# Column tiles take the halves of one block's columns; p and the constants go on ScalarE's queue

## The chip, the cores and the metric

The kernel runs on the eight cores of one Trainium2 chip. Each core holds one frame block of 64 tokens (three of the eight repeat another core's block), and each streams the whole set of weights for itself. The metric is device time in microseconds of the slowest core. Three runs of the kernel before gave 736.45, 737.21 and 739.7 us; the median is 737.21 us.

## The reference

One layer of a streaming encoder, in fp32, for 256 prompt frames and 64 sample frames of width 2048:

```python
n1 = rmsnorm(h, g_mix);  z = n1 @ w_in               # q | k | v | u | g_a | g_b
a = window_attention(q, k, v, ...) @ w_branch_a      # 16 heads of 64, window 128
d = pool_mix(u, ...) @ pool_group_w                  # 4 groups of 256
b = (d * pool_scale) @ w_branch_b
h = h + (sigmoid(g_a) * a + sigmoid(g_b) * b) @ w_out
h = h + square(relu(rmsnorm(h) @ w_up)) @ w_down     # 2048 -> 8192 -> 2048
gate = sigmoid(rmsnorm(h) @ w_ple_gate)
h = h + gate * rmsnorm(p @ w_ple_proj)               # p is 256 wide
y = rmsnorm(h, g_final)
```

Every product has 64 rows (tokens) per core against weights of 2048 columns and more, so there is little arithmetic per byte of weight.

## The kernel before

**The stream.** The host lays all weights out in the order of their use, as 128 partitions by 473,088 fp32 columns (242 MB). A *block* is 128 rows of a weight matrix by the columns of one *panel* (mostly 512 columns); a *slot* is 1024 columns of the stream, 512 KB; there are 462 slots. SyncE (SP) issues 158 loads (`load(n)`, L297 to L306), nearly all of three slots, into a ring of 27 slots (`RING`), each as soon as TensorE has counted the slots that stood there as `used`. Ahead of them SP issues the load of `p_raw` (L308), the per-layer embedding. ScalarE issues the small loads on its own queue: gains, the two halves of x, the constants (identity, distances, bands), the cache and the history.

**The products.** The stationary operand is 128 channels by 64 tokens of the activations, the moving one a block of weights. As 64 tokens fill only half of the array's columns, two matmuls run side by side in two column tiles (L388, L389): block k into partitions 0 to 63 of the PSUM bank `acc`, and block k + 1 into partitions 64 to 127. Each adds up half of the blocks, so the two halves of the bank have to be added at the end. Each matmul of fp32 stands in the records as two passes. KV and U (`WIDE`, L373) use 128 tokens and one tile.

**After a panel.** ScalarE copies the bank to `z`, 128 by 512 (L516). One slot later TensorE runs the *side job* of the panel (L460): for each 128 columns of z, a matmul with z as the stationary operand and `pair` as the moving one. `pair` is 128 by 64, two identities on top of each other, so this transposes the panel and adds its two halves at once. `pair` is made by GpSimd from the constants (L474). The result, channels by tokens, is taken up by ScalarE or VectorE for the next stage.

**What sets the order.** It is written out: `ORDER` lists the panels, from P (p @ w_ple_proj) over Q, KV, GA, U, GB, B, WA, WB, OUT, UP and DOWN to GATE; `JOBS_AFTER` says after which slot a side job stands. The last stage, GATE, has panels of 512, 512, 512, 256, 128 and 128 columns (GATE 0 to GATE 5).

## Time and profile before

| | |
|---|---|
| median of three runs | 737.21 us |
| the profiled execution's own time | 737.53 us |
| span of its slowest core (core 0) | 735.7 us |
| spans of the eight cores | 732.8 to 735.7 us |
| TensorE busy, core 0 | 556.9 us (76%), 2436 matmul passes |
| bytes moved by core 0's DMAs | 245.06 MB, mean 333 GB/s |
| mean granted clock, by core | 0.938 to 0.959 |

The slowest core decides the time. A busy share is an average over the span; what a stage waits for is read from its waits. The DMA slices show the mean busy share of the core's 16 DMA engines. TensorE's passes overlap, so the length of one is not the distance to the next: the distance between two starts is what one costs.

### The profile page before, as it was taken

The page shows a single profiled execution, that of the slowest core. Times are in us where ns is not written, and L with a number is a line of the kernel's source. Part 1 is how long each engine was busy: PE and PEld are TensorE (multiplying, and loading weights), DVE is VectorE, ACT ScalarE, POOL GpSimd, SP SyncE. Part 2 cuts the span into 40 slices and gives each one's busy share as a digit, 9 for nine tenths or more (in the row PEclk, how much of TensorE's full clock was granted, in tenths as well). Part 3 has the DMA queues.
Part 4 walks back from the last instruction along what each step waited for, and adds up shares of the span by engine and source line. Part 5 has one row for each costly group of instructions (what it writes and reads, how often), then busy time and mean ns, then how long its engine had stood idle before and what let it go on. Part 6 is the DMA issues. An engine that isn't in the chain of part 4 may idle for free.

```text
span 735.7 us, 5589 instructions; the slowest of 8 cores (732.8 to 735.7 us)
## 1 busy us (share of the span) xinstructions
PE 556.9 (76%) x2436; PEld 207.0 (28%) x2436; DVE 67.3 (9%) x156; ACT 71.0 (10%) x136; POOL 9.4 (1%) x14
## 2 busy tenths in 40 slices
PE   2599999998897867876767776667666776666876
PEld 0344444433333223222222222221121221211324
DVE  0421200000010112000000000000010000100214
ACT  1221311011010001000000000000000000000102
POOL 0020000000000000000000000000000000000001
PEclk9589999999899999999999999999999799999998
DMA  8999999999999999999999999999999999999993
GB/s 247 334 342 342 327 342 340 344 345 336 341 344 338 336 342 349 339 345 344 340 335 350 343 322 345 345 347 344 343 347 330 339 337 341 340 339 351 338 339 133
DMA packets 24072, 245.06 MB, mean 333 GB/s; under 512 B 2832, under 2 KB 2960, under 8 KB 4464
## 3 DMA queue, kind: packets, MB, share of 16 engines
q1 hardware_dynamic: 23184, 242.82, 96.9%
q10 hardware_dynamic: 864, 1.89, 0.9%
q8 instruction: 19, 0.31, 0.2%
q14 instruction: 5, 0.04, 0.0%
HBM read 243.85 MB, written 0.85 MB: 333 GB/s over the span
## 4 chain that ended last, share of the span: by engine, by line
DMA 70%; PE 28%; DVE 1%; issue 1%; ACT 0%; ACTq 0%; DVEq 0%; POOL 0%
DMA raw<-in_weights 67%; PE acc L388 17%; PE acc L373 6%; PE side L460 3%; DMA con<-in_consts 3%; PE side L438 1%; PE acc L389 0%; PE side L429 0%; ACT att L551 0%; ACT z L516 0%; PE side L444 0%; PE side L453 0%; PE side L411 0%; ACTq L573 0%; DVE att L632 0%
## 5 line engine op out<-in xcount | busy, mean ns | idle before, releaser
L388 PE MATMUL acc<-raw,hid 128*64 128x512 f32 x256 | 132.6, 661 | 59.9 <-DMA raw<-in_weights 59.8
L388 PE MATMUL acc<-raw,st_a 128*64 128x512 f32 x256 | 126.0, 623 | 55.0 <-DMA raw<-in_weights 52.6
L389 PE MATMUL acc<-raw,hid 128*64 128x512 f32 x256 | 132.7, 661 | 0.0
L389 PE MATMUL acc<-raw,st_a 128*64 128x512 f32 x256 | 126.2, 624 | 0.0
L388 PE MATMUL acc<-raw,x_st 128*64 128x512 f32 x160 | 78.5, 630 | 5.6 <-DMA raw<-in_weights 5.6
L389 PE MATMUL acc<-raw,x_st 128*64 128x512 f32 x160 | 78.5, 630 | 0.0
L388 PE MATMUL acc<-raw,st_b 128*64 128x512 f32 (+2 forms) x158 | 63.0, 534 | 19.3 <-DMA raw<-in_weights 19.0
L388 PEld LDWEIGHTS acc<-raw,hid 128*64 128x64 f32 x256 | 34.3, 147 | 153.2 <-DMA raw<-in_weights 93.1
L460 PEld LDWEIGHTS side<-pair,z 128*128 128x128 f32 x416 | 56.3, 209 | 56.0 <-issue 56.0
L460 PE MATMUL side<-pair,z 128*128 128x64 f32 x416 | 62.9, 299 | 10.7 <-POOL pair L474 8.7
L388 PEld LDWEIGHTS acc<-raw,st_a 128*64 128x64 f32 x256 | 31.5, 140 | 134.9 <-DMA raw<-in_weights 73.8
L389 PE MATMUL acc<-raw,st_b 128*64 128x512 f32 (+2 forms) x158 | 63.1, 535 | 0.0
L373 PE MATMUL acc<-raw,x_st 128*128 128x512 f32 x96 | 43.1, 598 | 0.0
L516 ACT ACTIVATE z<-acc,fac 128x512 f32<-128x512 f32 (+2 forms) x32 | 21.1, 660 | 225.5 <-PE acc L389 225.5
L516 ACT ACTIVATE z<-acc 128x512 f32<-128x512 f32 x22 | 13.1, 597 | 278.0 <-PE acc L389 278.0
L388 PEld LDWEIGHTS acc<-raw,st_b 128*64 128x64 f32 x158 | 19.2, 139 | 55.0 <-DMA raw<-in_weights 28.7
L389 PEld LDWEIGHTS acc<-raw,hid 128*64 128x64 f32 x256 | 34.3, 147 | 0.0
L388 PEld LDWEIGHTS acc<-raw,x_st 128*64 128x64 f32 x160 | 20.4, 141 | 45.7 <-issue 35.8
L389 PEld LDWEIGHTS acc<-raw,st_a 128*64 128x64 f32 x256 | 31.5, 140 | 0.0
L373 PEld LDWEIGHTS acc<-raw,x_st 128*128 128x128 f32 x96 | 17.6, 190 | 22.0 <-issue 22.0
L683 DVE TENSOR_TENSOR hid<-act_of 128x256 f32<-128x256 f32 x16 | 6.8, 425 | 185.2 <-ACT act_of L560 185.2
L388 PE MATMUL acc<-raw,b_st 128*64 128x512 f32 x32 | 18.2, 687 | 5.2 <-DMA raw<-in_weights 3.2
(113 smaller groups left out, 267.4 us busy)
## 6 DMA issues: line engine op xcount, KB each, us to landing
raw<-in_weights SPq DMA_DIRECT2D x151, 1536.0 KB, 38.1
raw<-in_weights SPq DMA_DIRECT2D x5, 512.0 KB, 35.0
raw<-in_weights SPq DMA_DIRECT2D x2, 1024.0 KB, 37.2
xt<-in_x ACTq DMA_DIRECT2D x2, 512.0 KB, 15.5
out_y<-sig SPq DMA_DIRECT2D x2, 256.0 KB, 2.1
con<-in_consts ACTq DMA_DIRECT2D x1, 256.0 KB, 23.2
out_kv_out<-kv ACTq DMA_DIRECT2D x1, 256.0 KB, 10.1
cached<-in_cache ACTq DMA_DIRECT2D x1, 128.0 KB, 26.7
```

The lines of the kernel that those rows point to most:

```text
L373: mm = nc.tensor.matmul(acc[n % ACCS][:, :], stationary(stage, j, k), w, start=k == 0, stop=k == depth - 1)
L388: nc.tensor.matmul(acc[n % ACCS][0:T, col:col + cols], stationary(stage, j, k), w, start=first, stop=last)
L389: mm = nc.tensor.matmul(acc[n % ACCS][T:P, col:col + cols], stationary(stage, j, k + 1), w2, start=first, stop=last)
L438: mm = nc.tensor.matmul(out[rows, i * KEYS:(i + 1) * KEYS], q[rows, c * T:(c + 1) * T], kt[rows, p * KEYS:(p + 1) * KEYS], start=True, sto ...
L460: mm = nc.tensor.matmul(out[:, c * T:(c + 1) * T], z_of(n)[:, c * P:(c + 1) * P], pair[:, :], start=job != LAST_GATE, stop=True)
L516: nc.scalar.activation(z_of(n)[:, 0:cols], acc[n % ACCS][:, 0:cols], ACT.Copy, scale=scale).then_inc(evacuated, 1)
L683: nc.vector.tensor_tensor(quad(hid, j), of, of, ALU.mult).then_inc(hid_ready, 1)
```

## The change

The two column tiles now take the two halves of the *same* block's columns: with a panel of 512 columns, tile 0 multiplies the block's first 256 columns and tile 1 the last 256, both with the same stationary operand (`halved`). The bank holds finished sums, in its two halves of the partitions, and is only half as wide. In the B stage each tile takes one group's 256 columns. ScalarE copies 128 by 256 instead of 128 by 512; the side job is then a plain transpose against the identity in the constants, two of 128 by 128 for a panel of 512 columns, and waits for the constants instead of for `pair`. The last two GATE panels (128 columns) and the `WIDE` stages are as before. The load of `p_raw` moves from SP's queue to the head of ScalarE's, the constants stand right behind it, ahead of the gains and x, and SP's first instruction is the first load of weights.

```diff
--- before.py
+++ after.py
@@ -116,6 +116,11 @@
 
 def columns(panel):
     return GATE_PANELS[panel[1]][1] if panel[0] == "GATE" else PANEL
+
+
+def halved(panel):
+
+    return panel[0] not in WIDE and columns(panel) > P
 
 
 def span(job):
@@ -305,10 +310,7 @@
                 nc.sync.dma_start(raw[:, begin % RING:begin % RING + end - begin],
                                   weights[u * P:(u + 1) * P, at:at + end - begin]).then_inc(raw_in[n % LOAD_SEMS], 16)
 
-            nc.sync.dma_start(p_raw[:, :], p_in).then_inc(p_loaded, 16)
-            load(0)
-            load(1)
-            for n in range(2, len(LOADS)):
+            for n in range(len(LOADS)):
                 load(n)
             for j, (first, end) in enumerate(Y_PARTS):
                 sp.wait_ge(y_done, j + 1)
@@ -364,12 +366,28 @@
                 while i < len(blocks):
                     stage, j, k, col, cols = blocks[i]
                     n, depth = ACC[stage, j], DEPTH[stage]
-                    if k % depth == 0 and col == 0 and n >= ACCS:
+                    if (k == 0 or stage == "B") and n >= ACCS:
                         pe.wait_ge(evacuated, n - ACCS + 1)
-                    side_by_side = stage not in WIDE
-                    need(*landing(load_with(at + (1 + side_by_side) * cols - 1)))
+                    taken_at_once = 4 if stage == "B" else 1 if stage in WIDE or halved((stage, j)) else 2
+                    need(*landing(load_with(at + taken_at_once * cols - 1)))
                     w = raw[:, at % RING:at % RING + cols]
-                    if not side_by_side:
+                    if stage == "B":
+
+                        for c in range(2):
+                            for rows, g in ((slice(0, T), 0), (slice(T, P), 1)):
+                                from_ = at % RING + (2 * g + c) * cols
+                                mm = nc.tensor.matmul(acc[n % ACCS][rows, 0:cols], stationary(stage, j, k + 2 * g + c),
+                                                      raw[:, from_:from_ + cols], start=c == 0, stop=c == 1)
+                        i, at = i + 4, at + 4 * cols
+                        continue
+                    if halved((stage, j)):
+
+                        for rows, half in ((slice(0, T), 0), (slice(T, P), cols // 2)):
+                            mm = nc.tensor.matmul(acc[n % ACCS][rows, 0:cols // 2], stationary(stage, j, k), w[:, half:half + cols // 2],
+                                                  start=k == 0, stop=k == depth - 1)
+                        i, at = i + 1, at + cols
+                        continue
+                    if stage in WIDE:
                         mm = nc.tensor.matmul(acc[n % ACCS][:, :], stationary(stage, j, k), w, start=k == 0, stop=k == depth - 1)
                         i, at = i + 1, at + cols
                         continue
@@ -456,6 +474,15 @@
                     n = ACC[job]
                     pe.wait_ge(evacuated, n + 1)
                     need(paired, 1)
+                    if halved(job):
+
+                        half = span(job)[1] // 2
+                        need(con_in, 16)
+                        for c in range(half):
+                            two = out[:, 0:2 * half * T].rearrange("p (r c t) -> p r c t", r=2, t=T)[:, :, c, :]
+                            mm = nc.tensor.transpose(two, z_of(n)[:, c * P:(c + 1) * P], const(C_IDENT, P))
+                        mm.then_inc(side_ready, 1)
+                        return
                     for c in range(span(job)[1]):
                         mm = nc.tensor.matmul(out[:, c * T:(c + 1) * T], z_of(n)[:, c * P:(c + 1) * P], pair[:, :],
                                               start=job != LAST_GATE, stop=True)
@@ -513,6 +540,7 @@
                     if n - ZS in last_job_of:
                         act.wait_ge(side_ready, last_job_of[n - ZS] + 1)
                     scale = fac[i][:, 0:1] if stage in FACTOR_OF else 1.0
+                    cols = cols // 2 if halved(panel) else cols
                     nc.scalar.activation(z_of(n)[:, 0:cols], acc[n % ACCS][:, 0:cols], ACT.Copy, scale=scale).then_inc(evacuated, 1)
 
             def consume(job):
@@ -567,11 +595,12 @@
                     if j == GATES - 1:
                         nc.scalar.activation(mx[:, 0:1], ones[:, 0:1], ACT.Sqrt)
 
+            nc.scalar.dma_start(p_raw[:, :], p_in).then_inc(p_loaded, 16)
+            nc.scalar.dma_start(con[:, :], consts).then_inc(con_in, 16)
             nc.scalar.dma_start(gain[:, :], gains_in).then_inc(gain_in, 16)
             for i in range(2):
                 n = KD * T
                 nc.scalar.dma_start(xt[:, i * n:(i + 1) * n], x[:, i * n:(i + 1) * n]).then_inc(x_in[i], 16)
-            nc.scalar.dma_start(con[:, :], consts).then_inc(con_in, 16)
             nc.scalar.dma_start(cached[0:T, :], cache).then_inc(cache_in, 16)
             act.wait_ge(zeroed, 1)
             nc.scalar.dma_start(before[T - HROWS:T, :], hist).then_inc(hist_in, 16)
```

How the instructions stand now, at three places. The first is TensorE's program from its start, before: `acc` is the bank of a panel's sums, `side` that of a side job, and the four panels of P have two blocks each.

```order
L388 MATMUL acc0<-raw,p_raw 64x512
L389 MATMUL acc0<-raw,p_raw 64x512
L388 MATMUL acc1<-raw,p_raw 64x512
L389 MATMUL acc1<-raw,p_raw 64x512
L460 MATMUL side0<-pair,z 128x64 x4
L388 MATMUL acc2<-raw,p_raw 64x512
L389 MATMUL acc2<-raw,p_raw 64x512
```

The same place now:

```order
L386 MATMUL acc0<-raw,p_raw 64x256 x4
L386 MATMUL acc1<-raw,p_raw 64x256 x4
L483 MATMUL side0<-con,z 128x2x64 x2
L386 MATMUL acc2<-raw,p_raw 64x256 x4
L483 MATMUL side1<-con,z 128x2x64 x2
```

A panel of two blocks has four matmuls of 256 columns in the place of two of 512, and a side job two transposes in the place of four matmuls. The second place is TensorE's program where GATE 3 ends and GATE 4 begins, before:

```order
L389 MATMUL acc2<-raw,st_b 64x256
L388 MATMUL acc3<-raw,st_b 64x128
L389 MATMUL acc3<-raw,st_b 64x128
...
L460 MATMUL side1<-pair,z 128x64 x2
L388 MATMUL acc3<-raw,st_b 64x128
```

And now:

```order
L386 MATMUL acc2<-raw,st_b 64x128 x24
L406 MATMUL acc3<-raw,st_b 64x128
L407 MATMUL acc3<-raw,st_b 64x128
...
L483 MATMUL side1<-con,z 128x128
L406 MATMUL acc3<-raw,st_b 64x128
```

GATE 3's side job stands where it stood, four pairs into GATE 4, with one transpose for two matmuls. The third place is the head of ScalarE's queue, before:

```order
L570 DMA gain<-in_gains_in 128x104
L573 DMA xt<-in_x 128x1024 x2
L574 DMA con<-in_consts 128x512
L575 DMA cached<-in_cache 64x512
L577 DMA before<-in_hist 16x1024
```

And now:

```order
L598 DMA p_raw<-in_p_in 128x128
L599 DMA con<-in_consts 128x512
L600 DMA gain<-in_gains_in 128x104
L603 DMA xt<-in_x 128x1024 x2
L604 DMA cached<-in_cache 64x512
L606 DMA before<-in_hist 16x1024
```

The halves of x stand behind three loads instead of one, and SP's queue has lost its first.

## Rows read from the trace of the kernel before

**Rows 1.** The page: head, engines busy, and the DMA's 40 slices in tenths

```profile
span 735.7 us, 5589 instructions; the slowest of 8 cores (732.8 to 735.7 us)
...
PE 556.9 (76%) x2436; PEld 207.0 (28%) x2436; DVE 67.3 (9%) x156; ACT 71.0 (10%) x136; POOL 9.4 (1%) x14
...
DMA  8999999999999999999999999999999999999993
```

**Rows 2.** The page: chain that ended last, by engine

```profile
DMA 70%; PE 28%; DVE 1%; issue 1%; ACT 0%; ACTq 0%; DVEq 0%; POOL 0%
```

**Rows 3.** Windows, core 0: columns named in the first line

```profile
core 0: us, PE busy (x) PEld busy (x) DVE busy (x) ACT busy (x) POOL busy (x), PEclk, DMA share, GB/s
...
3.00:12.00 9.00, 0.00 (x0) 0.00 (x0) 0.00 (x0) 1.28 (x1) 0.00 (x0) 1.00 0.87 205
...
14.00:20.00 6.00, 3.19 (x8) 0.47 (x4) 1.60 (x2) 1.50 (x3) 0.00 (x0) 1.00 1.02 399
...
60.00:190.00 130.00, 122.42 (x537) 51.18 (x537) 11.01 (x24) 20.49 (x46) 0.00 (x0) 0.97 1.00 340
...
500.00:700.00 200.00, 142.10 (x574) 43.66 (x576) 11.38 (x26) 6.67 (x12) 0.85 (x1) 0.92 1.00 341
```

**Rows 4.** The page: costliest groups, busy, mean ns and idle before

```profile
L388 PE MATMUL acc<-raw,hid 128*64 128x512 f32 x256 | 132.6, 661 | 59.9 <-DMA raw<-in_weights 59.8
...
L460 PE MATMUL side<-pair,z 128*128 128x64 f32 x416 | 62.9, 299 | 10.7 <-POOL pair L474 8.7
```

**Rows 5.** The page: DMA issues and queues

```profile
raw<-in_weights SPq DMA_DIRECT2D x151, 1536.0 KB, 38.1
...
q8 instruction: 19, 0.31, 0.2%
```

**Rows 6.** Timeline of core 0, 0 to 30 us: start, length, engine, line, idle

```profile
0.75 0.38 SPq L308 DMA_DIRECT2D p_raw<-in_p_in  x1
...
1.19 28.89 SPq L305 DMA_DIRECT2D raw<-in_weights  x10
...
13.51 1.11 PE L388 MATMUL acc<-raw,p_raw 128*64 128x512 f32 x1 [13.51 <-DMA raw<-in_weights]
...
25.41 0.32 POOL L474 TENSOR_TENSOR pair<-con 128x64 f32<-128x64 f32 x1 [23.72 <-DMA con<-in_consts]
...
25.87 1.94 PE L460 MATMUL side<-pair,z 128*128 128x64 f32 x8 [8.68 <-POOL pair L474]
```

**Rows 7.** Timeline of core 0's PE at 93 us: four transposes

```profile
93.10 0.60 PE L444 MATMUL side<-con,att 128*128 128x128 f32 x4
```

**Rows 8.** Timeline of core 0's PE near the end

```profile
718.51 1.08 PE L460 MATMUL side<-pair,z 128*128 128x64 f32 x8
...
719.88 0.38 PE L388 MATMUL acc<-raw,st_b 128*64 128x256 f32 x1
...
720.10 0.38 PE L388 MATMUL acc<-raw,st_b 128*64 128x256 f32 x1
...
723.58 0.66 PE L460 MATMUL side<-pair,z 128*128 128x64 f32 x4
...
726.43 0.32 PE L388 MATMUL acc<-raw,st_b 128*64 128x128 f32 x1
```

**Rows 9.** Windows, core 0, where its stream ends

```profile
724.00:726.00 2.00, 2.00 (x35) 1.83 (x33) 1.28 (x5) 0.64 (x2) 0.51 (x1) 1.00 0.12 45
...
725.60:725.80 0.20, 0.20 (x8) 0.20 (x6) 0.20 (x1) 0.08 (x1) 0.19 (x1) 1.00 0.05 20
```

**Rows 10.** Timeline of core 1's PE near its end

```profile
722.10 0.29 PE L388 MATMUL acc<-raw,st_b 128*64 128x128 f32 x1 [0.25 <-DMA raw<-in_weights]
```

**Rows 11.** Windows of core 5 (first) and core 6 after their streams

```profile
724.00:726.00 2.00, 2.00 (x27) 1.59 (x22) 0.80 (x4) 0.56 (x2) 0.33 (x1) 1.00 0.00 0
...
724.00:726.00 2.00, 2.00 (x17) 1.55 (x15) 0.21 (x1) 0.22 (x1) 0.00 (x0) 0.50 0.00 0
...
726.00:728.00 2.00, 2.00 (x18) 1.62 (x14) 0.91 (x5) 0.51 (x2) 0.33 (x1) 0.82 0.00 0
```

## The prediction, made before the changed kernel was run

> **What bounds the kernel now.** Four views, in this order. First the page's head [rows 1]: TensorE is busy 76% of the span, but the DMA engines show a 9 (90% or more) in all slices but the first and the last. Then the chain that ended last [rows 2]: 70% of it is DMA, 28% TensorE. Third the windows [rows 3]: from 60 to 190 us TensorE is busy 94% of the time and still working off a backlog, from 500 to 700 us 71%; the DMA share is 1.00 in both and the rate 340 and 341 GB/s. The rate does not depend on how busy TensorE is, nor on whether it lags. Fourth the groups [rows 4]: the first matmuls on `hid` stood idle 59.9 us, 59.8 of them for weights. So the weights' stream sets the time: 242 MB at 341 GB/s is 710 us, and what is left is the start (the first load is there at 13.5 us [rows 6]) and the tail after the last byte, some 10 us (735.7 less 725.8, where the stream's last packets still move [rows 9]). An edit changes the time only if it moves the stream's start, adds bytes to it, lowers its rate, or changes the tail.
>
> **The change, part by part.**
>
> *The products.* A slot is 1024 columns, two blocks of 512. Before, its work was two starts of a pair of 512-column passes (one in each column tile); now it is four starts of a pair of 256-column passes. GATE 3 shows that width already, one weight load per pass and tile as it will be everywhere: starts at 719.88 and 720.10, 0.22 us apart [rows 8]. A slot then costs 4 x 0.22 = 0.88 us; the stream brings one in 0.524 MB / 341 GB/s = 1.54 us. Cost zero, hidden by the waits for weights; without that cover it is still zero while the pace holds. The doubled weight loads lie under the passes in that same row.
>
> *The side jobs.* 51 of the 54 jobs over z lose four matmuls (eight passes, 1.08 us [rows 8]) for two transposes; four transposes took 0.60 us [rows 7], so two take about 0.35. That is 51 x 0.73 = 37 us of TensorE's time, and ScalarE's copies get narrower. All of it lies inside the waits for weights, so it is worth nothing until the stream has ended.
>
> *The start, TensorE.* Before, TensorE stood from 17 us until the constants had landed and `pair` was made (25.41 us), started the first side job at 25.87 [rows 6] and carried a backlog. Now the constants come with p, ahead of x. What is late next: x, behind 0.32 MB more of ScalarE's own queue (p and the constants), which delays the norm's sums that a job at slot 8 waits for. That queue brought its first 1.33 MB (gains, x, constants) by 25.41 us, so 0.32 MB are an estimated 6 us. TensorE then waits at slot 8 where it waited at slot 1 before; the ring holds 27 x 1.54 = 41 us, and the larger lag of before did not starve the stream from 60 to 190 us [rows 3]. Worth zero, both ways.
>
> *The start, SP.* SP's p load took 0.38 us and the weights' first issue came at 1.19 instead of 0.75 us [rows 6]. The stream starts 0.44 us earlier: -0.44 us. Bounds: 0 (if p's 64 KB and the constants only take the slots that are won) and -0.44.
>
> *More instructions to read.* Queue q8 read 19 pieces, 0.31 MB in all, 0.2% of 16 engines' time [rows 5]. Before there were 2436 passes, each with its weight load: 4872 instructions over 19 reads is 256 a read. Now: 872 blocks have four matmul instructions where two blocks shared two pairs, so +1744 passes; the side jobs lose 416 passes and get 103 transposes (one pass each) and 2 matmuls (4 passes): 3871 passes, 30 reads. 11 more reads of 16 KB are 0.18 MB; over 341 GB/s that is +0.53 us. Bounds: 0 and +0.85 (the page's 0.2% is 1.5 us for 19, so 0.85 for 11). I take +0.5. The Trainium skill ("Runtime: NRT & Kernel Launch", Instruction fetch mechanics) says that crossing a 16 KiB block of instructions costs one bump of a DMA queue, mostly hidden. By that the term would be 0; the rows cannot separate the two, since the reads are only 0.2% of the engines' time.
>
> *The tail.* In core 0 the stream's last packets move until 725.8 us [rows 9]; the last slot is begun at 726.43 [rows 8]. Between lie GATE 3's side job (0.66 us, to become one transpose, about 0.3) and three runs of unchanged passes. So at most 0.4 us go. In core 1 TensorE waited for weights again at 722.10, after GATE 3's side job [rows 10], so there a shorter job buys only a longer wait. I take -0.1; bounds 0 and -0.4. GATE 4's and GATE 5's jobs, the norm, VectorE's last two products and the output are unchanged.
>
> **The sum.** -0.44 + 0.5 - 0.1 = about 0, on a profiled execution of 737.53 us (span 735.7 and 1.8 around it), which is 0.3 above the median of 737.21. I predict 737.1 us.
>
> **The rivals.**
> 1. *The tail runs at half clock.* Core 6 ended its stream no later than core 5 but its granted clock was 0.50 from 724 to 726 and 0.82 to 728 us, where core 5 had 1.00 [rows 11]. That is 2 x 0.5 + 2 x 0.18 = 1.4 us of work lost. TensorE has less to do between waits now, so this may happen in the slowest core: 737.1 + 1.4 = 738.5. Against: nothing in the last slots' work is halved but one side job. The Trainium skill ("TensorE: Matmul & The Clock Gate", Part 4) says that transposes do not count as busy for the clock. By it this rival gains, as 103 transposes stand where 416 passes did; before has too few transposes to show it.
> 2. *The instruction reads fall on one DMA engine.* Every load's rows are spread over 16 engines, and a load is there when the last has delivered. By the 0.2%, a read takes 1.24 us of one engine; 11 more on one engine make its stream end 13.6 us later, less what was taken for them: 737.1 + 13.1 = 750. From 4 of 11 on the last engine it is slower by over 0.5%. Against: 19 reads on one engine would have put it 24 us behind the others before, and the share would fall over 24 us; it is 1.00 to 700 us, and the last 2 us before 726 hold 0.12 [rows 3, 9].
> 3. *TensorE becomes the bound*, because the two tiles do not run side by side on one stationary operand: 438 slots at 8 x 0.22 = 1.76 us make 771 us, 24 `WIDE` ones at the stream's 1.54 another 37; with 13.5 and 10 for start and tail, 831. Against: the starts at 719.88 and 720.10 are of such pairs (with different operands, though).
> 4. *The start gets faster by more.* From 3 to 12 us the DMA moved 205 GB/s, from 14 to 20 us 399 [rows 3]. If the new order of the small loads lifts the first stretch to the 341 of later, 9 x 136 / 341 = 3.6 us go, with the 0.44 it is 733.2 us. Against: all small loads still share the engines with the first weights, and nothing of them goes away.
>
> **Chances.** Forecast 0.76, rival 1 0.11, rival 2 0.04, rival 3 0.02, rival 4 0.07. Half a per cent (3.7 us) is about what a measurement of this kernel can tell from no change: the three runs alone span 3.3 us. The forecast and rival 1 lie within it, also rival 4 where it comes only in part: same 0.88, faster 0.06, slower 0.06. Range: down to 734.4 (most of rival 4), up to 740.0 (rival 1, and the highest of the runs before).
>
> **What would show it.** SP's first weights issued near 0.75 us; the first side job before 18 us instead of at 25.87; 30 reads on q8; about 3871 passes, TensorE's busy time less by the side jobs' 37 us, and its waits for weights longer by as much; DMA share 1.00 and 340 to 342 GB/s from 60 to 700 us; the rest after the last packets still about 10 us. Wrong would be: a 256-column pair dearer than 0.22 us at full clock, a rate off 341 by over 1 GB/s (1 GB/s is 2.1 us), or a last load whose engines end further apart.

## The result, and the profile after

The changed kernel took 739.13 us (median of 17 runs, 738.47 to 741.61) where the kernel before took 736.88 us (median of 17 runs, 736.43 to 739.7). The ratio is 1.003 with a 95% interval of 1.0021 to 1.0039: slower by 0.2 to 0.4%, some 2.2 us. That lies within the half per cent that the prediction could not tell from no change, and the time lies in its range. But with 17 runs a side the measurement is finer than that, and "no change" was wrong.

The page of the kernel after, to be read against [rows 1, 2, 5]: head, engines busy, the DMA's 40 slices, three of the queues, the chain by engine, and two of the issues (KB each, median us from issue to landing).

```profile
span 737.2 us, 8459 instructions; the slowest of 8 cores (733.6 to 737.2 us)
...
PE 517.2 (70%) x3871; PEld 292.1 (40%) x3871; DVE 67.3 (9%) x156; ACT 59.8 (8%) x136; POOL 9.4 (1%) x14
...
DMA  8999999999999999999999999999999999999993
...
q1 hardware_dynamic: 23040, 242.76, 96.7%
...
q8 instruction: 30, 0.49, 0.2%
q14 instruction: 5, 0.04, 0.0%
...
DMA 80%; PE 17%; DVE 1%; ACT 1%; issue 0%; ACTq 0%; DVEq 0%
...
raw<-in_weights SPq DMA_DIRECT2D x151, 1536.0 KB, 38.2
...
xt<-in_x ACTq DMA_DIRECT2D x2, 512.0 KB, 29.4
```

TensorE's busy time fell by 39.7 us (556.9 to 517.2), and the kernel got slower all the same: the chain is DMA for 80% instead of 70%. The weights' stream is as full as it was (9 in every slice but the ends). The passes are 3871 and the reads on q8 are 30, as worked out ahead.

The groups (busy, mean ns of one, idle before) show where TensorE's saved time went, against [rows 4]:

```profile
L386 PE MATMUL acc<-raw,hid 128*64 128x256 f32 x1024 | 130.0, 407 | 66.3 <-DMA raw<-in_weights 66.3
...
L483 PE MATMUL side<-con,z 128*128 128x128 f32 x103 | 23.4, 310 | 19.4 <-ACT z L544 16.2
```

The products on `hid` cost what they cost before (130.0 against 132.6 us). The jobs over z cost 23.4 instead of 62.9 us, and the waits for weights grew.

The start, from the timeline of core 5 (start, length, engine, line, idle before), against [rows 6]:

```profile
0.75 20.02 SPq L310 DMA_DIRECT2D raw<-in_weights  x10
0.76 0.40 ACTq L598 DMA_DIRECT2D p_raw<-in_p_in  x1
...
11.03 3.68 PE L386 MATMUL acc<-raw,p_raw 128*64 128x256 f32 x16 [11.03 <-DMA p_raw<-in_p_in]
...
17.42 0.32 POOL L501 TENSOR_TENSOR pair<-con 128x64 f32<-128x64 f32 x1 [15.73 <-DMA con<-in_consts]
...
17.84 0.66 PE L483 MATMUL side<-con,z 128*128 128x128 f32 x2 [3.13 <-POOL pair L501]
...
29.39 1.23 DVE L738 TENSOR_TENSOR x_st<-xt,gain 128x1024 f32<-128x1024 f32 x1 [28.38 <-DMA xt<-in_x]
```

The weights' first issue stands at 0.75 instead of 1.19 us, TensorE starts at 11.03 instead of 13.51 and the first side job at 17.84 instead of 25.87. The price is x, whose first half is taken up at 29.39.

Windows of core 5, against [rows 3, 9] (columns in the first line):

```profile
core 5: us, PE busy (x) PEld busy (x) DVE busy (x) ACT busy (x) POOL busy (x), PEclk, DMA share, GB/s
3.00:12.00 9.00, 0.97 (x6) 0.68 (x8) 0.00 (x0) 1.28 (x1) 0.00 (x0) 1.00 0.96 255
14.00:20.00 6.00, 2.87 (x14) 1.06 (x10) 0.00 (x0) 0.39 (x1) 0.32 (x1) 1.00 1.00 335
20.00:60.00 40.00, 25.23 (x113) 12.36 (x112) 14.14 (x26) 7.06 (x12) 4.24 (x2) 0.79 0.99 326
60.00:190.00 130.00, 113.49 (x761) 63.02 (x759) 11.02 (x24) 18.19 (x46) 0.00 (x0) 1.00 1.00 339
...
500.00:700.00 200.00, 133.09 (x1058) 76.51 (x1058) 11.37 (x26) 5.62 (x12) 0.85 (x1) 0.96 1.00 342
...
724.00:726.00 2.00, 2.00 (x31) 1.71 (x33) 0.29 (x1) 0.43 (x2) 0.00 (x0) 1.00 0.30 121
726.00:728.00 2.00, 1.85 (x28) 1.40 (x24) 1.10 (x4) 0.37 (x2) 0.51 (x1) 1.00 0.08 31
```

From 3 to 12 us the engines moved 255 GB/s instead of 205, but from 14 to 20 us 335 instead of 399. The rates from 60 us on are the old ones within 1 GB/s, which is too coarse to see 2 us of 737. A first sign of it is the last row but one: from 724 to 726 us the DMA share of this core is still 0.30, where it was 0.12 in core 0 before. The cores of one execution differ by more than that, so the loads have to be followed in all of them.

**A finer reading of the stream.** Each load's landing is counted in 16 parts, one for each DMA engine. For the last load I took, out of the trace's semaphore events, the mean time of its 16 parts, the time of the last part and the spread from first to last, and averaged over the eight cores; then the rest of the span (the tail). The first two rows are the two profiles that are shown above. Each row is one execution (us):

| kernel | extra reads | mean part | last part | spread | tail |
|---|---|---|---|---|---|
| before | 0 | 721.4 | 724.4 | 5.7 | 9.8 |
| changed | 11 | 722.6 | 725.9 | 7.1 | 9.6 |
| before, session 2 | 0 | 719.4 | 722.8 | 6.7 | 9.8 |
| changed, session 2 | 11 | 721.4 | 724.7 | 7.2 | 9.6 |
| before, session 4 | 0 | 719.8 | 722.7 | 5.6 | 9.9 |

So the tail is not what got longer. The last part is 1.5 us later in the first pair and 1.9 in session 2, the mean part 1.3 and 2.0. The unchanged kernel's own mean part differs by 2.0 us between its three executions, each in another session, so only rows of one session can be compared closely, and even those are one execution each. Read load by load, the changed kernel's stream (session 2, against the unchanged one) is 0.1 us early at load 6, then late by 0.7 at load 12, 0.6 at load 40, 1.1 at load 80, 1.8 at load 120 and 2.0 at load 157: apart from a step near the start, the delay builds up over the whole run.

### The profile page after: what moved, and what is told of

Its sections match the earlier page's. It is cut to its first block, busy times and chain, and to the rows that moved or that the text cites. A ratio compares the mean times of both kernels' runs of the same rounds, so it can differ in the third digit from the quotient of the medians.

```text
span 737.2 us, 8459 instructions; the slowest of 8 cores (733.6 to 737.2 us)
## 1 busy us (share of the span) xinstructions
PE 517.2 (70%) x3871; PEld 292.1 (40%) x3871; DVE 67.3 (9%) x156; ACT 59.8 (8%) x136; POOL 9.4 (1%) x14
## 2 busy tenths in 40 slices
DMA packets 24083, 245.24 MB, mean 333 GB/s; under 512 B 2832, under 2 KB 2960, under 8 KB 4464
## 4 chain that ended last, share of the span: by engine, by line
DMA 80%; PE 17%; DVE 1%; ACT 1%; issue 0%; ACTq 0%; DVEq 0%
DMA raw<-in_weights 76%; PE acc L386 11%; DMA xt<-in_x 4%; PE acc L391 4%; PE side L456 1%; PE side L483 1%; ACT att L613 0%; PE acc L406 0%; ACT att L579 0%; ACTq L603 0%; PE side L447 0%; PE side L462 0%; PE side L471 0%; DVE att L661 0%; DVE mx L667 0%
## 5 line engine op out<-in xcount | busy, mean ns | idle before, releaser
L386 PE MATMUL acc<-raw,hid 128*64 128x256 f32 x1024 | 130.0, 407 | 66.3 <-DMA raw<-in_weights 66.3
L386 PE MATMUL acc<-raw,st_a 128*64 128x256 f32 x1024 | 130.3, 403 | 62.7 <-DMA raw<-in_weights 61.0
L386 PE MATMUL acc<-raw,x_st 128*64 128x256 f32 x640 | 77.7, 391 | 14.3 <-DMA raw<-in_weights 14.3
L386 PE MATMUL acc<-raw,st_b 128*64 128x256 f32 (+1 forms) x512 | 60.7, 385 | 23.6 <-DMA raw<-in_weights 23.0
L386 PEld LDWEIGHTS acc<-raw,x_st 128*64 128x64 f32 x640 | 44.2, 139 | 42.9 <-DMA raw<-in_weights 14.7
L386 PEld LDWEIGHTS acc<-raw,st_b 128*64 128x64 f32 x512 | 35.0, 141 | 46.8 <-DMA raw<-in_weights 28.2
L483 PE MATMUL side<-con,z 128*128 128x128 f32 x103 | 23.4, 310 | 19.4 <-ACT z L544 16.2
L544 ACT ACTIVATE z<-acc,fac 128x256 f32<-128x256 f32 (+1 forms) x32 | 14.9, 466 | 249.5 <-PE acc L386 248.1
L386 PE MATMUL acc<-raw,b_st 128*64 128x256 f32 x128 | 17.5, 415 | 7.8 <-DMA raw<-in_weights 6.1
L386 PE MATMUL acc<-raw,a_st 128*64 128x256 f32 x128 | 15.9, 384 | 7.9 <-DMA raw<-in_weights 7.9
```

Source lines behind the costliest of these rows:

```text
L386: mm = nc.tensor.matmul(acc[n % ACCS][rows, 0:cols // 2], stationary(stage, j, k), w[:, half:half + cols // 2], start=k == 0, stop=k == de ...
L483: mm = nc.tensor.transpose(two, z_of(n)[:, c * P:(c + 1) * P], const(C_IDENT, P))
L544: nc.scalar.activation(z_of(n)[:, 0:cols], acc[n % ACCS][:, 0:cols], ACT.Copy, scale=scale).then_inc(evacuated, 1)
```

## The experiments

Eighteen runs were made in five sessions. The kernel before took 749.93, 735.92, 738.66, 735.54 and 736.71 us in them, so only ratios within a session are compared. Theory R says that the extra reading of instructions delays the weights. Its rivals: the order of the first loads (Q), the extra weight loads' traffic in the on-chip memory that the DMA writes to (W), and TensorE's pace or tail (T). The expectations of sessions 1 and 2 call R theory A (A1 if a read costs more than its bytes, A2 if it costs just them) and Q theory B; M, in session 5, says that a read costs its bytes and what the added matmuls do costs the rest.

**Session 1: the two parts alone, and more of one.** The queue change alone:

```diff
-            nc.sync.dma_start(p_raw[:, :], p_in).then_inc(p_loaded, 16)
...
+            nc.scalar.dma_start(p_raw[:, :], p_in).then_inc(p_loaded, 16)
+            nc.scalar.dma_start(con[:, :], consts).then_inc(con_in, 16)
             nc.scalar.dma_start(gain[:, :], gains_in).then_inc(gain_in, 16)
```

> The kernel before with the queue change alone (p and the constants at the head of ScalarE's queue, SyncE only weights). Theory A, the loss of 2.2 us comes from the extra instructions that are read: this run is at 736.4 to 736.9 us, ratio 0.999 to 1.000, 19 reads on q8, and all later loads land 0 to 0.4 us earlier than before. Theory B, the loss comes from the start, because the stream and the small loads now meet: ratio about 1.002 to 1.003, 738.5 to 739 us, and the loads after the tenth land 0.7 us or more later than before.

Measured: ratio 1.0011 (0.9998 to 1.0024), 19 reads.

The column tiles alone, with the loads in the old order (the after kernel with `p_raw` back ahead of the weights on SyncE, and `con` back behind x):

> The changed kernel with the queues as before: p at the head of SyncE's queue, the constants behind x. Only the column tiles, the copies and the side jobs are changed. Theory A (instruction reads): 30 reads on q8 and 738.5 to 739.5 us, ratio 1.002 to 1.003. Theory B (the start): 736.9 to 737.4 us, ratio 1.000 to 1.0007, the extra being the 0.5 us that the bytes of 11 more reads take.

Measured: 1.0014 (0.9995 to 1.0032), 30 reads. Neither part was told from nothing here.

The kernel before with each tiled matmul cut into two of half the columns, in the same column tiles as before:

```diff
+                    cuts = 2 if stage != "B" and cols > P else 1
+                    part = cols // cuts
+                    for c in range(cuts):
+                        nc.tensor.matmul(acc[...][0:T, at_:at_ + part], stationary(stage, j, k), w[:, of], ...)
+                        mm = nc.tensor.matmul(acc[...][T:P, at_:at_ + part], stationary(stage, j, k + 1), w2[:, of], ...)
```

> The kernel before with every tiled matmul of more than 128 columns cut in two of half the width, column tiles, copies, side jobs and queues as before: only TensorE's instruction count grows, by 1744 passes to 4180, so about 33 reads on q8 for 19. Theory A1, a read costs more than its bytes (by unevenness between the 16 DMA engines): 738.5 to 740 us, ratio 1.002 to 1.004, and the 16 parts of the last load lie further apart than the 5.7 us (mean of the cores) of before, at 7 us or more. Theory A2, a read costs its bytes: 14 x 16 KB is 0.7 us, ratio 1.001. Theory B (the start): ratio 1.001 or less.

Measured: 1.005 (1.003 to 1.007), 33 reads. Of the change it has only that TensorE runs more matmul instructions, each with its weight load, and it is slower. That pointed at theories R and W.

The changed kernel with each matmul cut in two once more (parts of 128 columns):

> The changed kernel with every halved matmul cut in two again (128 columns instead of 256, 64 in GATE 3): 3488 more passes, 7359 in all, so about 57 reads on q8 for 30 after the change and 19 before. Everything else is as in the changed kernel. TensorE's time for a slot stays under the stream's 1.54 us if the pace of 128 columns is the 0.11 us that the last GATE panels show (16 x 0.11 = 1.8 at most if weight loads of 0.14 us set it, less otherwise; its waits show which). Theory A1 (each read costs about 0.2 us of time, as 2.2 us for 11): 27 more reads add 5 us or more, 744 us, ratio 1.010. Theory A2 (bytes alone): 27 x 16 KB is 1.3 us, 740.4 us, ratio 1.005. Theory B (the start): as A2.

Measured: 1.007 (1.0053 to 1.0086). Its page:

```profile
PE 530.1 (70%) x7359; PEld 456.1 (60%) x7359; DVE 67.5 (9%) x156; ACT 59.6 (8%) x136; POOL 9.4 (1%) x14
...
q8 instruction: 58, 0.95, 0.5%
```

TensorE is still busy only 70%, with the DMA engines 90% busy or more in every slice but the first and the last, so its pace (T) is no explanation; but there are 58 reads, and the last load's 16 parts end 11.7 us apart, where those of its session's other three kernels end 7.1 to 7.3 us apart.

**Session 2: the change again, and the queue.** The kernel before once more, to show what the comparison itself can tell:

> The kernel before, unchanged, against itself: what the comparison calls a difference where there is none. Every theory: ratio 1.000, within 0.001. Its profile gives the landing times of the loads on the chip on which the next three run.

Measured: 0.9998 (0.9984 to 1.0012).

The changed kernel once more:

> The changed kernel once more, on the chip of the control. If the slowdown belongs to the kernel and not to the chip: ratio 1.002 to 1.004. Theory A (instruction reads): all loads up to the tenth land as in the control or earlier, and the delay grows evenly after it, to 1.2 us or more in the last. Theory B (the start): the delay of 0.7 us is there by the 20th load (110 us) and the rest is the bytes of the reads.

Measured: 1.0044 (1.0027 to 1.006).

The kernel before with only `p_raw` moved to the head of ScalarE's queue:

> The kernel before with p's load at the head of ScalarE's queue; the constants stay behind x, SyncE has only weights. My prediction's step: -0.44 us, ratio 0.9994. Theory B1 (the stream loses by starting together with the small loads): ratio 1.001 to 1.002, the first loads land earlier than in the control and those after the tenth later.

Measured: 0.9996 (0.998 to 1.0011). And with only the constants moved, ahead of the gains and x:

> The kernel before with the constants ahead of the gains and x on ScalarE's queue; p stays at the head of SyncE's. TensorE's first side job comes before 20 us instead of at 25.9. My prediction's step: ratio 1.000. Theory B2 (the order of the small loads, or TensorE's work from 17 to 60 us meeting the stream, costs the stream): ratio 1.001 to 1.002, with the loads between 50 and 110 us late by 0.5 us or more against the control.

Measured: 1.0003 (0.999 to 1.0017). The last parts land at 722.8 and 722.7 us in these two, as in the unchanged kernel (722.8). Neither move by itself is the cause. The two together, with the tiles as before, were only run in session 1 (1.0011, 0.9998 to 1.0024), and the change without them measured 1.0014 there and 1.0022 in session 3, where the whole change measured 1.003 and 1.0044. So theory Q falls as the main cause, but that up to some 1 us of the loss comes from the new order is not excluded. The start of the kernel with p moved:

```profile
0.75 1.31 SPq L305 DMA_DIRECT2D raw<-in_weights  x3
0.76 0.40 ACTq L567 DMA_DIRECT2D p_raw<-in_p_in  x1
```

The stream does start 0.44 us earlier, and nothing comes of it. The lead can be followed load by load: the first load's mean part lands at 8.7 us in this kernel and at 12.2 in the unchanged one, and by load 6 the two stand at 42.5 and 42.6. The small loads, 1.6 MB in all, share the engines with the first weights in either order, and once they are in, the same bytes have been moved.

**Session 3: passes that need no weights.** The kernel before with two matmuls of one zero column, adding nothing, ahead of each tiled pair:

```diff
+                    if stage != "B" and not first and not last and (stage, j) != LAST_GATE:
+                        need(filled, 2)
+                        for _ in range(2):
+                            nc.tensor.matmul(acc[...][0:1, col:col + 1], zeros[:, 0:1], zeros[:, 0:1], start=False, stop=False)
```

> The kernel before with two more matmuls ahead of most pairs of tiled matmuls, on one column of zeros by one column of zeros, added to an open sum (adds 0). Tiles, copies, side jobs and queues as before; next to no data is read from SBUF. TensorE has 1915 matmuls for 1223 of before and 1992 of the changed kernel, so about 30 reads on q8, as many as the changed kernel. Theory R (what costs is that more instructions are read): the loads' landing grows late evenly over the run, by 1 us or more in the last, ratio 1.0015 to 1.003. Theory W (what costs is the doubled loading of stationary operands from SBUF while the stream writes there): only the bytes' 0.5 us, ratio 1.0007.

Measured: 1.0062 (1.0046 to 1.0078), 30 reads. Five instead of two of them:

> As the run before it, with five instead of two: 2953 matmuls, about 46 reads on q8, 27 more than the kernel before. Theory R: 27 reads at 0.1 to 0.18 us each, 2.7 to 4.9 us, ratio 1.004 to 1.0065, and the 16 parts of the last load 8 us apart or more. Theory W: the bytes' 1.3 us, ratio 1.0018.

Measured: 1.0149 (1.013 to 1.0168), 46 reads. Two of them, with a stationary operand of 64 columns instead of one (`zeros[:, 0:64]`, into 64 partitions):

> As the first of these with two extra matmuls, but with a stationary operand of 64 columns of zeros instead of one: instructions and reads as there (30), and four more weight loads of 128x64 per slot, which is what the halved tiles add too. Theory R: as the first of these, ratio 1.0015 to 1.003, no more. Theory W: slower than it by 1.5 us or more, ratio 1.002 to 1.004 where that one has 1.0007.

Measured: 1.0049 (1.0029 to 1.007), 30 reads. And the column tiles alone again:

> The tiles, copies and side jobs of the changed kernel with the queues of before, once more, on the chip of the three runs beside it. If the tiles carry the slowdown: ratio 1.002 to 1.004. If half of it belongs to the queues: 1.001 to 1.0015.

Measured: 1.0022 (1.001 to 1.0034), 30 reads. The last load in the kernels of session 3:

| kernel | extra reads | mean part | last part | spread | tail |
|---|---|---|---|---|---|
| tiles alone | 11 | 723.9 | 727.3 | 7.2 | 9.7 |
| two zeros, 1 column loaded | 11 | 724.1 | 727.0 | 6.6 | 12.3 |
| two zeros, 64 columns loaded | 11 | 723.9 | 727.0 | 6.5 | 11.5 |
| five zeros | 27 | 725.7 | 729.6 | 8.0 | 15.3 |

The groups of the weight loads in the first and the second kernel with two zeros (busy, mean ns, idle before):

```profile
L392 PEld LDWEIGHTS acc<-zeros 128*1 128x1 f32 x1384 | 47.1, 81 | 311.6 <-issue 175.4 <-DMA raw<-in_weights 133.5
```

```profile
L392 PEld LDWEIGHTS acc<-zeros 128*64 128x64 f32 x1384 | 125.4, 138 | 266.9 <-DMA raw<-in_weights 139.7 <-issue 123.7
```

The second loads 64 times the columns, is busy with it 78 us longer, and its stream ends at the same time: theory W falls. All three kernels with 30 reads end their streams at 727.0 to 727.3 us whatever else they do, the one with 46 at 729.6. The unchanged kernel was not profiled in session 3. What the zeros cost beyond this is their tail, 1.7 to 5.5 us longer, as TensorE is slower once the weights are there; that part is T, and the change has none of it (9.6 us).

**Session 4: fewer reads, and the same bytes as data.** The kernel before once more:

> The kernel before once more, as control of the three runs beside it. Every theory: ratio 1.000 within 0.0013, last part of the last load at the time of the first control within 1 us if the chip is alike, the last load's parts 5.7 to 6.7 us apart.

Measured: 1.0009 (0.9994 to 1.0024).

The second tile's matmuls left out but for the first of each panel, so that nearly half of the products are missing:

```diff
...
-                    mm = nc.tensor.matmul(acc[n % ACCS][T:P, col:col + cols], stationary(stage, j, k + 1), w2,
-                                          start=first, stop=last)
+                    stationary(stage, j, k + 1)
+                    if first:
+                        mm = nc.tensor.matmul(acc[n % ACCS][T:P, col:col + cols], stationary(stage, j, k + 1), w2,
+                                              start=True, stop=True)
```

> The kernel before without the second column tile's matmuls but the first of each panel (their part of the products is left out): 824 matmuls for 1223, about 13 reads on q8 for 19, TensorE's time per slot as before since the tiles run side by side. Theory R (each read costs 0.15 to 0.2 us): 0.9 to 1.2 us faster, ratio 0.998 to 0.999. If the cost only begins above some number of reads: ratio 1.000.

Measured: 0.9997 (0.9983 to 1.001). Its page:

```profile
span 731.9 us, 3993 instructions; the slowest of 8 cores (728.8 to 731.9 us)
...
PE 559.1 (76%) x1638; PEld 205.4 (28%) x1638; DVE 67.2 (9%) x156; ACT 71.1 (10%) x136; POOL 9.5 (1%) x14
...
q8 instruction: 13, 0.21, 0.2%
```

With 6 reads fewer the profiled execution ends its stream at 720.8 (last part) where the unchanged one has 722.7 us, which speaks for R; its timed runs do not bear it out (1.2 us less is the lower end of the interval; the profiled execution is the fastest of the twelve). Inconclusive.

Eleven more loads of 16 KB of data on ScalarE's queue, one after each of the first eleven UP panels, as 16 rows of 1 KB, so that all engines take part:

```diff
+                    if j < 11:
+                        nc.scalar.dma_start(spare[(j % 8) * 16:(j % 8) * 16 + 16, (j // 8) * 256:(j // 8) * 256 + 256],
+                                            weights[16 * (j % 8):16 * (j % 8) + 16, 0:256]).then_inc(spare_in, 16)
```

> The kernel before with 11 more loads of 16 KB on ScalarE's queue, one after each of the first 11 UP panels, each of 16 rows of 1 KB, so one packet for each of 16 engines. The bytes of the changed kernel's extra reads, spread evenly. Bytes alone: +0.5 us, ratio 1.0007. If any transfer between the weights' packets costs as a read does: ratio 1.002 to 1.003.

Measured: 1.0011 (1.0002 to 1.0019). The same as one row of 16 KB, one packet on one engine:

```diff
+                        nc.scalar.dma_start(spare[j:j + 1, :], weights[j:j + 1, 0:4096]).then_inc(spare_in, 16)
```

> As the run before it, but each of the 11 loads is one row of 16 KB, served by one engine. If all fall on the same engine, its part of the last load comes up to 11 x 0.96 = 10.6 us late and the run is 6 to 10 us slower, ratio 1.008 to 1.014: that would show that what counts is when the last of the 16 engines is done, not the bytes. If the engines level such a delay out: +0.5 us, ratio 1.0007, as with the even ones.

Measured: 1.0031 (1.002 to 1.0042), with last parts at 724.0 us against 723.3 for the even loads and 722.7 for the unchanged kernel. Of the last kernel's page:

```profile
DMA packets 24094, 245.24 MB, mean 334 GB/s; under 512 B 2843, under 2 KB 2971, under 8 KB 4475
...
q8 instruction: 19, 0.31, 0.2%
```

It moves the 245.24 MB that the changed kernel moves. Eleven times 16 KB cost 0.8 us spread over the engines (their bytes are 0.53 us at 341 GB/s) and 2.3 us in single pieces. The pieces come between 302 and 431 us. At load 100 (477 us) the last of its 16 parts lands 3.9 us after the next to last, where that gap is 0.7 in the unchanged kernel; the spread is 8.9 there and 7.5 at the end. So many of the pieces fell on one and the same engine, and part of its delay is made good. The mean of the 16 parts is at the end where the unchanged kernel has it (719.8 us).

**Session 5: nothing but reads.** The kernel before, with twelve waits on a count that has long been reached behind each slot from the 14th on; no data is read or written by them. The trace has 2694 instructions more, six for each of 449 slots, as the expectation has it, and not twelve:

```diff
                 products(slot)
+                for _ in range(12 if slot > 12 else 0):
+                    pe.wait_ge(filled, 1)
```

> The kernel before with 2694 more instructions on TensorE, each of which only waits for semaphores that have long been reached, 6 after each slot from the 13th on. No matmul is added, nothing is read from SBUF or written. About 29 or 30 reads on q8 as in the changed kernel. Theory R (reading instructions costs): 1.6 to 3 us slower, ratio 1.002 to 1.004, last load's mean part 1.5 us later than in the control of its chip type. Theory M (what the added matmuls do costs, reading only its bytes): +0.5 us, ratio 1.0007.

Measured: 1.003 (1.0019 to 1.0042), the very ratio of the change. Its page:

```profile
span 736.8 us, 8283 instructions; the slowest of 8 cores (733.8 to 736.8 us)
...
PE 558.4 (76%) x2436; PEld 219.8 (30%) x2436; DVE 67.4 (9%) x156; ACT 71.1 (10%) x136; POOL 9.5 (1%) x14
...
q8 instruction: 30, 0.49, 0.2%
```

The passes and TensorE's busy time are those of the kernel before; only the reads went from 19 to 30. Its last parts land at 725.4 us (the unchanged kernel was not profiled in session 5) and its tail is 9.8 us, as before. So more instructions on TensorE are enough for the whole loss, without matmuls, weight loads, tiles or queue order (W, Q and T all absent). It doesn't separate the reading of an instruction from anything else that each instruction brings with it.

The same on another engine: 2816 writes of one element on GpSimd, which is idle.

```diff
+            for i in range(2816):
+                nc.gpsimd.memset(spare[0:1, i:i + 1], 0.0)
```

> The kernel before with 2816 more memsets of one element on GpSimd, in its idle time before the last stage (about 11 reads on GpSimd's instruction queue, within the first half of the run at most). TensorE's instructions as before, 19 reads on q8. Theory R: 1.6 us or more slower, ratio 1.002 or more, if a read on any engine's queue costs the same. Theory M: +0.5 us, ratio 1.0007.

Measured: 1.0054 (1.004 to 1.0068). Two rows of its page:

```profile
q14 instruction: 27, 0.22, 0.1%
...
L485 POOL MEMSET spare<- 1x1 f32 x2816 | 93.9, 88 | 29.0 <-issue 29.0
```

GpSimd's instructions are read by q14, in pieces of half the size: 22 more of them, 0.18 MB, the same bytes as eleven of q8's. They cost more, 4.0 us, though every engine the kernel waits for has unchanged work. When they were read shows in a window of core 0, from 55 to 180 us (all packets, and q14's):

```profile
DMA packets 4011, 42.13 MB, mean 337 GB/s; under 512 B 458, under 2 KB 458, under 8 KB 602
...
q14 instruction: 24, 0.20, 0.5%
```

24 of the 27 stand in it. The loads are late from then on: against the unchanged kernel of session 4 the mean part is late by 0 us at load 9 (56 us), 1.9 at load 40 (203 us) and 2.2 at the end, the last part by 7.1 at load 40 and 4.8 at the end. At load 40 the last of the 16 parts lands 5.5 us after the next to last (0.3 in the unchanged kernel): GpSimd's reads mostly fell on one engine, like the single pieces of data. TensorE's did not: the same gap is 0.6 us at the end in the kernel with the waits and 0.4 and 0.2 in the two profiles of the change, 0.7 to 1.3 in those of the kernel before; only with 58 reads is it larger, 3.0 us. That the writes themselves disturb the stream is not excluded by this run.

**The cost of a read.** For each kernel the time over the kernel before (ratio less 1, by its session's time), less what its tail is longer than 9.8 us, by the reads it has more:

| kernel | extra reads | us more | of it tail | us a read |
|---|---|---|---|---|
| changed | 11 | 2.2 | 0 | 0.20 |
| changed, again | 11 | 3.2 | 0 | 0.29 |
| tiles alone, session 1 | 11 | 1.0 | 0.1 | 0.09 |
| tiles alone, again | 11 | 1.6 | 0 | 0.15 |
| waits only | 11 | 2.2 | 0 | 0.20 |
| two zeros, 1 column | 11 | 4.6 | 2.5 | 0.19 |
| two zeros, 64 columns | 11 | 3.6 | 1.7 | 0.17 |
| five zeros | 27 | 11.0 | 5.5 | 0.20 |
| before, cut in two | 14 | 3.7 | not taken off | 0.27 |
| changed, cut in two | 39 | 5.2 | 0 | 0.13 |
| second tile mostly left out | -6 | -0.2 | 0 | 0.04 |
| GpSimd's writes (8 KB reads) | 22 | 4.0 | 0 | 0.18 |

It is 0.09 to 0.29 us where instructions were added, near 0.2 in most, and 0.04 (up to 0.2 by its interval) where some were left out. It is no constant: the changed kernel cut in two has 39 reads more and 0.10 to 0.17 us a read by its interval. (The tail of the kernel before cut in two was 10.6 us in a profile in which one die's clock was 0.80; less 0.8 it would be 0.21.) Sixteen KB at the stream's 341 GB/s are 0.048 us.

**At its own place a read costs less.** The traces give each read's time, so the interval from one load's landing to the next (mean part, mean of the eight cores, loads 12 to 153) can be compared with the same interval of the unchanged kernels (mean of three profiles), by whether one more read falls into it. By a straight-line fit one read more makes its interval longer by 0.078 us in the changed kernel, 0.077 in its second profile, 0.066 in the kernel with the waits and 0.080 in the one with six reads fewer (standard errors 0.011 to 0.013); over all ten profiles with more reads it is 0.04 to 0.08. A read's packet takes 0.97 us on the mean in the changed kernel (1.18 in its second profile), and a sixteenth of that is 0.06: the reads' delay is about what it would be if each held one engine for its own time and the others went on. Eleven times the fitted delay is 0.7 to 0.9 us. The rest of the 2.2 us, more than half, is not found where the reads are; it is spread over the run.

## Why the prediction was wrong, step by step

**What held.** The weights' stream is the bound, before and after. The pace of the products: two rows of the timeline after, at full clock with the weights there,

```profile
81.07 1.08 PE L386 MATMUL acc<-raw,x_st 128*64 128x256 f32 x8
...
82.67 1.51 PE L386 MATMUL acc<-raw,x_st 128*64 128x256 f32 x12
```

give 0.43 us for two pairs more, 0.22 a pair, as [rows 8] had it. Rival 3 (TensorE the bound) is out. The side jobs: 39.5 us less (62.9 to 23.4) against 37, hidden. The counts: 3871 passes, 30 reads. The tail: 9.6 against 9.8 us, where -0.1 was forecast; with a granted clock of 1.00 from 724 to 728 us in the slowest core there was no half clock, and rival 1 did not come. The mean clock of the cores, 0.942 to 0.966, is no lower than before (0.938 to 0.959), with 103 transposes where 416 passes stood.

**What failed: the term for the instructions to read.** It was put at +0.5 us, bounds 0 and +0.85. It is about +2.2: the kernel with nothing but waits added, at the same 30 reads, is 2.2 us slower (1.4 to 3.1). That is outside of both bounds. The term was on the list and the count of reads right; the price was wrong. I had priced a read by its bytes, and the upper bound by the time that its packets took, shared out over 16 engines, and took it that more instructions cost nothing but that. At the reads' own places this price nearly holds (0.7 to 0.9 us for eleven); what was missing is the larger part, which comes with the same instructions and stands elsewhere in the run. Sharing out is no safe rule either: the same bytes as data cost 0.8 us where they fell on all engines and 2.3 where each fell on one. A read's packet is 16 KB in one piece too (30 packets, 0.49 MB), but TensorE's do not pile up on one engine, so this is not the explanation of the changed kernel.

By the rule of the Trainium skill that was set beside this term ("Runtime: NRT & Kernel Launch", Instruction fetch mechanics: crossing a 16 KiB block costs a bump of a queue, mostly hidden) it would have been 0. Here it isn't: with the DMA engines 1.00 busy from 60 to 700 us, the kernel with only waits added measures 1.003.

**What also failed: the start, -0.44.** The stream's first issue did come 0.44 us earlier, and by load 6 the lead was gone; p alone measures 0.9996 (0.998 to 1.0011), an interval of 2.3 us that doesn't exclude 0.44, and the last parts land where they did. The step took the stream for something that ends earlier when it starts earlier; over the first 42 us it is the sum of all loads that counts, and no byte went away. The other bound, 0, was the right one. Rival 4 (3.6 us to be had from the order of the small loads; its 733.2 left out the +0.5 and the -0.1 of the sum) falls by the same runs: the engines moved 50 GB/s more from 3 to 12 us (+0.45 MB) and 64 less from 14 to 20 us (-0.38 MB).

**x was mis-sized too, at no cost.** Its first half is taken up at 29.39 us; in the kernel before the same instruction stood at 14.35. That is 15 us, not 6, as p and the constants stand ahead of it while the weights have the engines. The ring covered it: the DMA share is 0.99 from 20 to 60 us. The step of 0.7 us between loads 6 and 12 falls into this stretch (326 GB/s in core 5, 336 in core 0 before). The kernels that move p alone or the constants alone have it too, 0.3 and 1.0 us late at load 12, and take no more time than the kernel before; I take it to be no cause of the 2 us, which the kernel with the waits has without it (level with the unchanged one of session 4 to load 20, 2.5 late at load 157, of which the chip may be up to half: the kernel before itself took 1.2 us more in session 5 than in session 4). It is argued and not shown, as said of theory Q.

**Rival 2 in part.** It said that the reads fall on one engine, at 1.24 us each and 13 us in all. The 1.24 came from a rounded 0.2%; the packets themselves took 0.97 us. TensorE's reads do not fall on one engine, but GpSimd's mostly do, and so do many of the single pieces of data. Eleven of those, at 0.74 us each, put 8 us on their engine and cost 2.3, so most of it was made good. But for the remark that four of eleven on the last engine would do for half a per cent, no chance was given to a cost between +0.85 and +13, and there the truth lay. Both pictures had the reads as the only cost of more instructions.

With the two terms put right, the sum is 0 + 2.2 - 0.1 = +2.1 us; measured were 2.25. As the 2.2 was taken from these runs, that is no test of it.

**What stays open.** That more instructions on TensorE cause the loss is shown. How they do it is shown for the smaller part only. The larger part slows all 16 engines: the mean part is late (2.0 us in session 2, 1.3 in the first pair), and the spread grows by only 0.5 us in the one and 1.4 in the other. In all kernels with more work for TensorE its reads and instructions rise together, about 256 to a read, so what each instruction does beside being read, its own entries in the profiler's record among it, is a rival that no run separates: each timed run has every core's span and clock on record, so none is known to be free of that record. One hint speaks against a price by the instruction alone: GpSimd's 2816 cost 4.0 us where TensorE's 2694 cost 2.2. It would fit a price by the read as well as the pile on one engine, and was one kernel on another engine. No kernel here that does the whole work beats the kernel before: the nearest, p alone moved, is at 0.9996.

## What to carry to other kernels

Where the DMA engines are full all the time, instructions are not free even on an idle engine. Count their reads on the page's queue rows (256 of TensorE's instructions to a read here) and expect a loss of 0.1 to 0.3 us for each, of which only some 0.07 us stand at the read itself; so a rewrite that takes work off an engine but doubles its instructions can lose. Starting a stream earlier by reordering small loads gained nothing that could be measured here, as the same bytes have to pass.

## What was not expected of the hardware

2694 instructions that do nothing made the kernel 0.3% slower (1.0019 to 1.0042), with all engines' work as before; 2816 one-element writes on an idle GpSimd 0.5% (1.004 to 1.0068), and by load 40 one of the 16 parts of its loads lay 5.5 us behind all others. Eleven transfers of 16 KB in one piece cost 2.3 us (1.0020 to 1.0042), in 16 rows 0.8 (1.0002 to 1.0019). And the 16 parts of one load, after 700 us of full engines, land 5.6 to 7.3 us apart in the unchanged kernel and in those with a part of the change or the whole, so a load is there that much after its first part.
